# Block 1's softmax, recurrence and modulation chunks, and block 2's second MLP, rearranged

**Trace summary.** How to read it: one execution, slowest core, us unless ns; L and a number is a source line. 1 busy time by engine, 2 the same in 40 slices (tenths; PEclk the granted TensorE clock), 3 DMA queues, 4 the chain that set the end, 5 groups by cost and what they waited for, 6 DMA issues and landing times.

```text
span 1801.1 us, 31532 instructions
## 1 busy us (share of the span) xinstructions
PE 1700.5 (94%) x12250; PEld 1581.7 (88%) x12250; DVE 1038.6 (58%) x2209; ACT 896.1 (50%) x1472; POOL 1160.9 (64%) x768
## 2 busy tenths in 40 slices
PE   6989999999999899999998989999999899889997
PEld 6888899998999888999998978888888688689997
DVE  6577445868356874458685565974445455642223
ACT  6645556434576455564444775232323353564443
POOL 6877687778779776777867733444444343068884
PEclk9999999999999999999999999999999989999999
DMA  5443455777545434647776523555454322035552
GB/s 196 153 141 130 132 181 186 251 261 259 190 152 165 141 130 129 202 156 253 244 244 221 193 71 104 177 177 186 175 187 169 135 94 77 18 129 188 187 178 80
DMA packets 83413, 299.00 MB, mean 166 GB/s; under 512 B 9152, under 2 KB 11456, under 8 KB 83008
## 3 DMA queue, kind: packets, MB, share of 16 engines
q1 hardware_dynamic: 81648, 294.04, 48.4%
q10 hardware_dynamic: 1616, 2.95, 0.5%
HBM read 295.90 MB, written 1.05 MB: 165 GB/s over the span
## 4 chain that ended last, share of the span: by engine, by line
PE 65%; DVE 15%; POOL 5%; ACT 5%; DVEq 5%; issue 3%; DMA 1%; ACTq 0%; SPq 0%
PE bank L963 19%; PE bank L966 19%; PE bank L967 19%; POOL wlo L913 5%; DVE bank L1916 3%; DVEq L1909 2%; DMA raw<-in_stream 1%; DVEq L2061 1%; DVE split_acts L1867 1%; DVE acts L2130 1%; ACT whi L1406 1%; DVE bank L2209 1%; PE bank L1113 1%; PE bank L1127 1%; DVE bank L2217 1%
## 5 line engine op out<-in xcount | busy, mean ns | idle before, releaser
L913 POOL TENSOR_TENSOR wlo<-raw,whi 128x256 fp32r<-128x256 f32 (+1 forms) x756 | 1155.3, 1554 | 619.2 <-ACT whi L1406 618.8
L963 PE MATMUL bank<-split_acts,whi 128*128 128x256 f32 (+1 forms) x3484 | 1058.9, 304 | 33.7 <-DVE split_acts L1867 15.7
L966 PE MATMUL bank<-split_acts,whi 128*128 128x256 f32 (+1 forms) x3484 | 1046.1, 300 | 0.0
L967 PE MATMUL bank<-split_acts,wlo 128*128 128x256 f32 (+1 forms) x3484 | 1045.5, 300 | 0.0
L963 PEld LDWEIGHTS bank<-split_acts,whi 128*128 128x128 f32 x3484 | 670.8, 193 | 70.0 <-issue 21.2
L966 PEld LDWEIGHTS bank<-split_acts,whi 128*128 128x128 f32 x3484 | 671.6, 193 | 20.7
L967 PEld LDWEIGHTS bank<-split_acts,wlo 128*128 128x128 f32 x3484 | 671.2, 193 | 20.7
L1406 ACT ACTIVATE whi<-raw 128x1024 fp32r<-128x1024 f32 x459 | 482.2, 1054 | 369.7 <-PE bank L963 316.0
L1916 DVE SCALAR_TENSOR_TENSOR bank<-raw,acts,bank 128x512 f32<-128x512 f32 x252 | 182.0, 752 | 36.3 <-DMA raw<-in_stream 24.8
L2542 DVE SCALAR_TENSOR_TENSOR acts<-bank,acts 128x256 f32<-128x256 f32 x104 | 47.3, 480 | 145.9 <-PE bank L967 145.9
L1867 DVE TENSOR_TENSOR split_acts<-bank,split_acts 128x256 fp32r<-128x256 f32 (+1 forms) x214 | 98.7, 461 | 49.9 <-ACT split_acts L1551 19.8
(11 more groups left out here) (283 smaller groups left out, 1604.2 us busy)
## 6 DMA issues: line engine op xcount, KB each, us to landing
raw<-in_stream SPq DMA_DIRECT2D x555, 512.0 KB, 3.4
acts<-in_x SPq DMA_DIRECT2D x1, 1024.0 KB, 6.4
acts<-in_ctx ACTq DMA_DIRECT2D x1, 1024.0 KB, 5.8
acts<-in_const ACTq DMA_DIRECT2D x1, 1024.0 KB, 7.8
out<-acts SPq DMA_DIRECT2D x8, 128.0 KB, 2.0
acts<-in_const SPq DMA_DIRECT2D x1, 723.0 KB, 8.5
acts<-in_p ACTq DMA_DIRECT2D x2, 256.0 KB, 3.1
acts<-in_const ACTq DMA_DIRECT2D x1, 320.0 KB, 4.8
```

What stands on the lines that cost most here:

```text
L913: last = nc.gpsimd.tensor_tensor(wlo[slot][:, cols], raw[source][:, cols], whi[slot][:, cols].bitcast(F32), ALU.subtract)
L963: first = nc.tensor.matmul(out_ap, w_hi, hi_act(k), start=(k == 0), stop=False)
L966: nc.tensor.matmul(out_ap, w_hi, lo_act(k), start=False, stop=False)
L967: last = nc.tensor.matmul(out_ap, w_lo, hi_act(k), start=False, stop=(k == k_tiles - 1))
```

**Starting point.**

| what | value |
|---|---|
| time, median of 3 runs | 1800.8 us (1799.9 to 1800.97) |
| the profiled execution: its own time | 1802.9 us |
| its span in the trace | 1801.1 us |
| busy: TensorE matmul, weight load | 1700.5 us (94%), 1581.7 us (88%) |
| busy: VectorE, ScalarE, GpSimd | 1038.6 us (58%), 896.1 us (50%), 1160.9 us (64%) |
| mean granted clock of TensorE | 0.982 of full |
| matmuls in 105 to 120 us and 610 to 625 us (the first attention step of each layer) | 55, 76 |
| matmuls in 445 to 460 us and 955 to 970 us (the tile "sum" of each layer of block 1) | 72, 73 |
| matmuls in 20 us of block 2's second MLP (1620 to 1780 us) | 169 |

**Task.**

```python
def first_block(x, p, ...):                       # block 1
    for i in range(DEPTH):                        # DEPTH = 2
        z = rmsnorm(x, mix_norm[i]) @ w_in[i]
        y_a = rglru_branch(...) @ w_br_a[i]       # recurrence h = a*h + b over the tokens
        y_b = mla_branch(...) @ w_br_b[i]         # softmax attention, 8 heads
        y_c = fox_branch(...) @ w_br_c[i]         # softmax attention, 8 heads, with decay
        x = x + (g0 * y_a + g1 * y_b + g2 * y_c) @ w_o[i]
        hf = rmsnorm(x, ffn_norm[i]) @ w_gate_up[i]
        x = x + (jax.nn.silu(hf[..., :D_FF]) * hf[..., D_FF:]) @ w_down[i]
        x = x + sigmoid(rmsnorm(x, ple_norm[i]) @ w_ple_gate[i]) * (p[i] @ w_ple[i])

def modulate(h, shift, scale):
    return h * (1 + scale[:, None, :]) + shift[:, None, :]

# block 2, each layer (layer 0 mixes by pooling, layer 1 by attention)
sh1, sc1, g1, sh2, sc2, g2 = split(silu(c) @ ada_w[i] + ada_b[i], 6)
h_lat = h_lat + g1[:, None, :] * y_l
m_l = modulate(rms_norm(h_lat, norm_g[i, 1]), sh2, sc2)
h_lat = h_lat + g2[:, None, :] * sq_relu_mlp(m_l, mlp_w1[i], mlp_w2[i])   # square(relu(m @ w1)) @ w2
```

**Change tried.** Four things:

- `exp` of block 1's softmax writes the exponentials into the second half of the PSUM bank that held the scores, and `normalise` reads them there and writes the probabilities to SBUF. Before, both worked in place in SBUF.
- The recurrence tiles `lru_core` come later in VectorE's list (tile 0 behind the evictions of `fv` and `rotk`, the others one attention step later), and ScalarE splits up to three weight chunks between its activations for the recurrence.
- The 24 mod chunks of a layer are spread 8, 8, 8 over the three parts of the feed-forward instead of 9, 6, 9, and the tile "sum" comes 5 tiles behind the last of them instead of 2.
- In block 2's second MLP the activations are multiplied by gain only, before the root is known, and split at once. The shift stands in two extra columns of the moving operand (258 wide instead of 256), so its product with `w1` falls out beside the rest. The root is applied at the eviction: multiply by the reciprocal root, then add the shift's column and take the maximum with 0. The sum of squares is a tile within the first pair of products.

The diff, cut to its core:

```diff
 SUM_CHUNKS = 4
-SUM_BEHIND = 2
+SUM_BEHIND = 5
+SUM_BEHIND2 = 2
...
-FFN_PLACES = {**{("hg", 0, j): 1 for j in range(1, 10)}, **{("dn", 0, n): 1 for n in range(1, 7)},
-              **{("hg", 1, j): 1 for j in range(9)}}
-ALL_TAIL_TILES, LAYER_MODS = with_sums(TAIL_TILES, FFN_PLACES)
+FFN_PLACES = {**{("hg", 0, j): 1 for j in (1, 2, 3, 4, 6, 7, 8, 9)}, **{("dn", 0, n): 1 for n in range(8)},
+              **{("hg", 1, j): 1 for j in (0, 1, 2, 3, 5, 6, 7, 8)}}
+ALL_TAIL_TILES, LAYER_MODS = with_sums(TAIL_TILES, FFN_PLACES, SUM_BEHIND)
...
+            def square_sum(o, cols):
+
+                pe.wait_ge(sq2_used, norms * (KT - 1))
+                nc.tensor.matmul(o, ones[:, 0:128], sq2[:, cols], start=True, stop=False)
+                pe.wait_ge(sq2_ready, norms * KT)
+                return nc.tensor.matmul(o, ones[:, 0:128], last_sq[:, cols], start=False, stop=True)
...
+                    moving, width = (with_shift, 258) if kind == "w1" else (lambda a, k: side(a, k, 1), 256)
+                    if kind == "w1":
+                        pe.wait_ge(shift_lo, 2)
                     first_split = {"q": 32, "w1": 48}[kind]
                     for k in range(KT):
+                        if kind == "w1" and k == KT // 2:
+                            norms += 1
+                            square_sum(open2(("ss", 1, 1))[:, 0:256], slice(256, 512)).then_inc(gemm_done, 1)
                         w_hi, w_lo, opens = weights(2)
                         pe.wait_ge(m_split, first_split + k + 1)
-                        hi, lo = side(m_hi, k, 1), side(m_lo, k, 1)
+                        hi, lo = moving(m_hi, k), moving(m_lo, k)
...
-                    sc.activation(tile(pr, u % 2)[:, 0:nk], tile(lg, u % 2)[:, 0:nk], ACT.Exp, scale=-1.0,
+                    sc.activation(half(s_bank[u % 2])[:, 0:nk], tile(lg, u % 2)[:, 0:nk], ACT.Exp, scale=-1.0,
                                   bias=nmax[u % 2], accum_out=rsum[u % 2]).then_inc(exp_done, 1)
...
-                    if t == ("qr", 0):
+                    if t == ("kn", 0):
                         lru_high(0)
...
-            squares2(one_side, lambda k: side(h, k, 1), lambda k: moved_out2(("o", k)))
+            def gained_split(k):
+
+                if k >= 2:
+                    act.wait_ge(m_split, scaled_before + k - 1)
+                g = gain_col(1, 1, k, 1)
+                sc.activation(gained_home[k % 2], side(h, k, 1), ACT.Copy, scale=g)
+                sc.activation(side(m_hi, k, 1), side(h, k, 1), ACT.Copy, scale=g).then_inc(m_act, 1)
...
             root2(("ss", 1, 1))
-            modulated(1, 1, (1,), ("ss", 1, 1))
             hidden2(1)
...
-                    p = tile(pr, u % 2)[:, 0:nk]
-                    v.tensor_scalar(p, p, rinv[u % 2], None, ALU.mult).then_inc(p_done, 1)
+                    v.tensor_scalar(tile(pr, u % 2)[:, 0:nk], half(s_bank[u % 2])[:, 0:nk], rinv[u % 2], None,
+                                    ALU.mult).then_inc(p_done, 1)
...
-                lru_core(0)
                 for m in range(2):
                     b = arrived(("fv", m))
...
                 left(v.tensor_copy(rcol[:, 2:4], b[:, 0:2]), ("col", "kv"))
                 v.drain()
+                lru_core(0)
...
-                    if n in (0, 1, 2):
-                        lru_core(n + 1)
+                    if n in (1, 2, 3):
+                        lru_core(n)
...
+            def normed_hidden(b, dst):
+
+                v.tensor_copy(stat[:, 20:21], b[:, 0:1])
+                v.tensor_tensor(b[:, 2:258], b[:, 2:258], rstd_mlp, ALU.mult)
+                v.drain()
+                v.tensor_scalar(dst, b[:, 2:258], stat[:, 20:21], 0.0, ALU.add, ALU.max).then_inc(tiles_out, 1)
+                v.drain()
...
             norm_rstd2(("ss", 1, 1))
-            modulated(1, 1, (1,))
             hidden2(1)
```

More of the change, by code:

```diff
@@ L82, with with_sums @@
 SUM_CHUNKS = 4
-SUM_BEHIND = 2
-def with_sums(tiles, places):
+SUM_BEHIND = 5
+SUM_BEHIND2 = 2
+def with_sums(tiles, places, behind):
     out, n, last = [], 0, max(tiles.index(t) for t in places)
     for i, t in enumerate(tiles):
-        if i == last + SUM_BEHIND:
+        if i == last + behind:
             out.append(("sum",))
@@ L267 @@
                             ("w2", range(8 if q < QUARTERS - 1 else 4))) for j in js]
-ALL_TILES2, _n = with_sums(TILES2, dict(MLP_PLACES))
+ALL_TILES2, _n = with_sums(TILES2, dict(MLP_PLACES), SUM_BEHIND2)
 assert DEPTH * LAYER_MODS + _n == DEPTH * 6 * KT
@@ L703, in build @@
         small = take(24 * DEPTH)
-        f_z, f_ab, f_den, f_s = (ti[:, i * 256:(i + 1) * 256] for i in range(4))
+        f_z, f_den, f_s = (ti[:, i * 256:(i + 1) * 256] for i in (0, 2, 3))
         f_s2, f_p = rec[:, 0:256], rec[:, 256:512]
+        f_ab = f_p
         def Cp(lay, name, j=0):
@@ L757, in build @@
         k_rstd, logits2 = x, squares
+        rstd_mlp = x[:, 0:256]
         c_square = [bank[4], bank[5]]
@@ L765, in build @@
         m_hi, m_lo = AR[:, 0:4096], AR[:, 4096:8192]
+        shift_at = [a.rearrange("p (k c) -> p k c", c=512)[:, :, 254:256] for a in (m_hi, m_lo)]
+        gained_home = [bank[5][:, 0:256], bank[6][:, 0:256]]
         pool_lo = AR[:, 8192:12288]
@@ L772, in C2 @@
             return const2[:, at:at + w]
+        mods = mod.rearrange("p (l k t s) -> p l k t s", l=DEPTH, k=6, s=2)
         def mod_col(l, part, t, s):
@@ L789, in side, with with_shift @@
             return a[:, t * 512 + s * 256:t * 512 + (s + 1) * 256]
+        def with_shift(a, t):
+            return a[:, t * 512 + 254:t * 512 + 512]
         raw_in = [sem(f"raw_in{i}") for i in range(RING)]
@@ L857, in build @@
         o2_out, o2_hi, o2_lo = sem("o2_out"), sem("o2_hi"), sem("o2_lo")
+        shift_hi, shift_lo = sem("shift_hi"), sem("shift_lo")
         result_ready = sem("result_ready")
@@ L1217, in gemm2 @@
                 kind = t[0]
-                if (kind == "v" and t[-1]) or t in FIRST_OF_PAIR or t in BY_SIDE:
+                if (kind == "v" and t[-1]) or t in FIRST_OF_PAIR or t in BY_SIDE or t == ("ss", 1, 1):
                     return
@@ L1225, in gemm2 @@
                     banks = [b, open2(SECOND_OF_PAIR[t])]
+                    moving, width = (with_shift, 258) if kind == "w1" else (lambda a, k: side(a, k, 1), 256)
+                    if kind == "w1":
+                        pe.wait_ge(shift_lo, 2)
                     first_split = {"q": 32, "w1": 48}[kind]
                     for k in range(KT):
+                        if kind == "w1" and k == KT // 2:
+                            norms += 1
+                            square_sum(open2(("ss", 1, 1))[:, 0:256], slice(256, 512)).then_inc(gemm_done, 1)
                         w_hi, w_lo, opens = weights(2)
                         pe.wait_ge(m_split, first_split + k + 1)
-                        hi, lo = side(m_hi, k, 1), side(m_lo, k, 1)
+                        hi, lo = moving(m_hi, k), moving(m_lo, k)
                         for j in range(2):
-                            o = banks[j][:, 0:256]
+                            o = banks[j][:, 0:width]
                             cols = slice(j * P, (j + 1) * P)
@@ L1254, in gemm2 @@
                         norms += 1
[L1255 to L1258, removed]
+                        last = square_sum(o, cols)
                 elif kind == "sum":
@@ L1294, in gemm2 @@
                     o = b[:, 0:512] if l == 0 else b[:, 0:256]
-                    if kind == "w1":
+                    if kind == "w1" and l == 1:
+                        last = product(b[:, 0:258], lambda k: with_shift(m_hi, k), lambda k: with_shift(m_lo, k), KT)
+                    elif kind == "w1":
                         last = product(o, part(m_hi), part(m_lo), KT)
@@ L1411, in split_for, with split_one @@
                     split()
+            def split_one(t):
+                if Split.chunk < N_SPLITS and RAW_OF[("split", Split.chunk)] <= REACH[t]:
+                    split()
             def split_ahead(t):
@@ L1594, in _ @@
                 sc.drain()
+                split_one((lay, ("fv", 0)))
                 for j in range(4):
@@ L1627, in _ @@
                         attended(n // 2 - 1)
-                    if n in (1, 2, 3):
-                        lru_high(n)
+                    if n in (2, 3, 4):
+                        lru_high(n - 1)
                     if n == 3:
@@ L1851, in _ @@
                     sc.activation(tile(oh_hi, hd), o32b, ACT.Copy).then_inc(o2_hi, 1)
-            squares2(one_side, lambda k: side(h, k, 1), lambda k: moved_out2(("o", k)))
+            def gained_split(k):
[4 more added lines that the diff above has]
+                sc.activation(side(m_hi, k, 1), side(h, k, 1), ACT.Copy, scale=g).then_inc(m_act, 1)
+            for k in range(KT):
+                moved_out2(("o", k))
+                if k == 0:
+                    for c in range(2):
+                        shift = mods[:, 1, SH2, :, 1]
```

(36 more changed lines are left out.)

**Outcome.** The edit saved 1.3% of the run time.

The changed kernel takes 1777.8 us (median of 4 runs, 1774.0 to 1779.5) against 1800.4 us before (median of 4). The ratio is 0.987, with a 95% interval of 0.9853 to 0.9886. That is 22.5 us less. The profiled execution took 1776.4 us, its span is 1774.6 us, and the mean granted clock rose from 0.982 to 0.988 of full.

The account below looks back on a forecast made before the run. TensorE, busy for 94% of the span, was taken to bound the kernel. The terms summed to 10 + 2 + 10 + 7 + 1 - 3 = 27 us won, giving 1774 us, with a range of 1764 to 1788 us.

Parts of the forecast that it names:

- The second MLP: Block 2, 1595 to 1610 us: 8.3 us lost in square, root, modulation and slow clock; 1.5 us stay, 7 us won.
- The term for the longer evictions: Second MLP: each of 32 evictions grows by 0.43 us, a copy and two drains; 2 us charged for four w1-to-w2 turns.
- The charge of 3 us: Second MLP's costs in the sum: 2 us for longer evictions, under 1 us for two more columns.
- The tile "sum": TensorE's 11.4 us of waits: three tiles later shrinks the 5.7 us wait to about 1 us; 10 us for both layers.
- The softmax: Block 1's scaling, 9.24 us to about 0.4 by reading PSUM; 10 us of transposes' waits and 2 us of halved clock.
- The recurrence tiles: Later recurrence tiles free the fv evictions: 1 us won.
- the way to the slow side: Another SBUF-to-SBUF operation held 9 us per layer, hidden tiles 0.5 us late at 32 w1 tiles: 1808 us; slower 0.04.

**Why the prediction was nearly right in time and wrong in a cause.**

The time lies in the forecast range: 1777.8 us for 1774 us, and 22.5 us won where 27 were forecast. The sum came out by luck in part, by errors that cancel.

The main cause of the measured gain is that TensorE's holes were closed at three kinds of places. By matching matmuls of the two profiled executions, which lie 26.6 us apart, block 2's second MLP gave 8.2 us, the two tiles "sum" 7.2 and 6.5 us, and the first attention steps of block 1's two layers 8.5 and 6.1 us. Against this, a new hole ahead of the attention of layer 1 cost 9.0 us. So the head and attention of layer 0 won 9.5 us in all, and those of layer 1 lost 5.2 us.

**The second MLP (forecast: 7 us, less 3 for longer evictions and wider products).** Right in mechanism: each of the six kernels that have this part won 8.1 us around its start, and the four others nothing. The products follow the eighth output tile k by k. In 15 us TensorE issues 129 matmuls instead of 59, and its clock stays at the full 2.4 GHz level where it had fallen to half. The term for the longer evictions was too high. An eviction on VectorE did grow from 0.43 us to 0.16 + 0.42 + 0.48 = 1.06 us, but TensorE shows not one wait between 1590 and 1755 us; also the turns from w1 to w2 cost nothing. The charge of 3 us should have been 0.

**The tile "sum" (forecast: 10 us, the wait shrinking to 1 us).** Right in mechanism, somewhat small in size. The two waits of 11.4 us in all are gone entirely, and 13.7 us were won around them. With the later place alone undone the waits were 7.8 us and 2.5 us were left of that gain, so the place is worth some 11 us there; by difference, the even spreading of the chunks, which the forecast left out, is worth the rest. In total that kernel took 1782.2 us, only 4.4 us more; its execution won more elsewhere, for reasons that aren't shown.

**The softmax (forecast: 12 us, by reading PSUM instead of SBUF).** The size is near what the two first attention steps won, 8.5 + 6.1 = 14.6 us, but not by that cause. This is the step that failed: "reading PSUM instead should bring it to about 0.4 us", and with it the waits should go. It brought that instruction to 0.35 us and won nothing. With the exponentials in PSUM alone, the kernel took 1799.7 against 1800.9 us, because the next operation of VectorE with two inputs in SBUF was held for 8.9 us instead. With the exponentials put back to SBUF in the changed kernel it took 1773.8 us: nothing was lost. The operation that is held is only the victim. It is held until a long run of GpSimd without a gap ends (112 us in layer 0 of the kernel before). ScalarE made no weight splits during its recurrence activations, GpSimd idled for 5.6 us, and in layer 0 then caught up from 81 to 112 us, across the first attention step. The part of the change that ended this was one that the prediction didn't mention, the up to three weight splits between those activations. Added alone to the kernel before they took away both holds and gave 1795.1 us (5.3 us less): they won the same 8.5 and 6.1 us at the first attention steps, and 3.2 and 5.6 us were lost ahead of them, as the evictions of fv waited behind recurrence tile 0. Moving that tile alone gave nothing (1801.5 us). Both together, in the changed kernel, gave layer 0 its 9.5 us. Yet taking the splits out of the changed kernel cost nothing in total (1778.4 us): an operation of the decay was held instead, for 8.0 us in layer 0 and 7.3 us in layer 1, but the mask copies of layer 1 no longer were.

**The recurrence tiles (forecast: 1 us).** Half right. With tile 0 moved behind the fv evictions TensorE won 2.8 us there in layer 0 of the changed kernel. The other tiles, one attention step later, cost time: with them a step earlier again the kernel took 1769.1 us, 8.7 us less.

**Layer 1.** The forecast counted it like layer 0. There the mask copies, SBUF to SBUF, came while GpSimd was in a run, and the first was held for 7.5 us. In the kernel before they had come within such a run as well and got through in 0.70 to 0.82 us; why they were caught now isn't shown. With their input, the sum of a rotation, left in PSUM, and nothing else changed, the kernel took 1765.7 us, 12.1 us less. That is the main reason why 22.5 us were won and not some 35. The prediction had named just this as the way to the slow side ("another SBUF-to-SBUF operation of VectorE, such as the masks' copies"), for both layers; it came true in one of them.

On the rule behind it, the Trainium skill, in "SBUF — State Buffer", section "Who interferes with whom", says that VectorE and GpSimd share a second pair of ports; that copies and tensor_scalar within SBUF can take it, except in the form that writes out its accumulator; that an instruction with two SBUF inputs contends with GpSimd's reads; and that one with at most one SBUF input outside the 2-port modes doesn't contend. No run shows the ports themselves. The other three agree with the runs here: 9.24 us for the plain scaling in SBUF, 0.35 us with an accumulator, 8.87 us for the operation with two SBUF inputs, 0.48 us for the copies that read PSUM within a GpSimd run of 28.8 us.

What stays open: why an operation is sometimes let in within a run of GpSimd and sometimes not before its end; why undoing the later place of the sum cost 11 us at the sums and 4.4 us in total; and whether the 4.1 us between the changed kernel and the one with the exponentials back in SBUF (1773.8 us) are more than the spread of the runs, 1774.0 to 1779.5 us. The 8.7 us of the earlier recurrence tiles (four runs from 1765.8 to 1774.3 us) are more, but only 3.6 us of them are placed.

**What to carry to other kernels.**

When one instruction of VectorE takes 9 us for 0.35 us of work, look at GpSimd's timeline before touching the instruction: if the end of its run is the end of the hold, moving one victim to PSUM can just hand the hold to the next. That happened with the exponentials (nothing won), where the recurrence in SBUF came next; it didn't with the mask copies (12.1 us won), where the next work was in PSUM. Either keep every operation that needs two SBUF streams out of that run, or remove what makes GpSimd fall behind and catch up, here a producer (ScalarE) that paused. Compare traces by matching the nth matmul: a total that fits the forecast can hide a gain of 9.5 us and a loss of 5.2 us from the same mechanism in two layers.

**What the runs showed of the hardware that was not expected.**

- A long hold lasts until GpSimd's run of instructions ends, not until its running instruction ends: 9.24 us, over 13 subtractions of about 0.74 us that began meanwhile, ending within 0.1 us of the run (kernel before, 102.76 us). All 13 holds of 7.3 to 11.0 us in the traces of this case end 0.1 to 0.3 us behind the end of a run. The same section of the Trainium skill says that whoever issues first gets the shared pair for the whole instruction and that the other fully blocks; the measured hold is longer by the whole queue behind that instruction.
- It isn't certain: with the accumulating scale the operation with two SBUF inputs was held for 8.80 us in layer 0 and got through in 1.12 us in layer 1, both times in the midst of a run. The plain mask copies of the kernel before got through in 0.70 to 0.82 us within runs that held the scaling for 9.24 and 8.68 us.
- The clock adds to it: behind the 7.5 us hold in layer 1 the granted clock was 0.64, 0.50 and then 0.84 in three stretches of 5 us, the full level having been granted until 580 us.
